# Three channel tiles of the second SSD half projected within the first half's scan, and the prompt tokens' last norm made within the sample's mixer

## The edit

In the first half's scan, the last 4 units per tile (units 4 to 15 of the prompt, 8 to 31 of the sample) each issue two of the eight matmuls of one projected tile of the second half, for channels 0 to 2, in PSUM bank 7; ScalarE copies a finished tile out one unit later, to a pad area of its own in the space of the second half's `yz`. From there on other users of the scan's spare banks rotate over two banks, not three. The second half projects channels 3 to 5 only. The norm of tile 0 moves: its squares and sums run between the sample's second-half projections, its modulation one feature block at a time in `ssd_out`. The sums of tile 1 stand after output block 3 of the second token tile, and those of tile 2 after the second pair of the second FFN.

```diff
+                self.ahead = 3
+                self.pad2 = view(sb, MA.base + MA.off - NCK * 1024, self.ahead * self.PADN, BF16)
+                self.pads = [[self.padv[:, j, :] for j in range(6)] for _ in range(2)]
+                self.pads[1][0:self.ahead] = [self.pad2[:, j * self.PADN:(j + 1) * self.PADN] for j in range(self.ahead)]
+                self.ahead_tiles = [(j, tl) for j in range(self.ahead) for tl in range(self.NTL)]
+                self.ahead_slot = 4 * NCK - 4 * len(self.ahead_tiles)
...
+        rstd_ahead = cst[:, 128:640]
+        sq_ahead = MIX[1].xcX.rearrange("p j (h t) -> p (j h) t", h=2)
# TensorE, ffn
+                    if (i, b, jj, t) == (2, 0, 1, 0):
+                        norm_sums(2, 2, sq8)
# TensorE, ssd
-                    ssd_project(M, g, [(j, tl) for j in range(6) for tl in range(NTL)])
+                    ssd_project(M, g, [(j, tl) for j in range(M.ahead, 5) for tl in range(NTL)])
+                    if w == 1:
+                        norm_sums(2, 0, sq_ahead)
+                    ssd_project(M, g, [(5, tl) for tl in range(NTL)])
+                    e.wait_ge(*at("pad0", w, g))
...
-                def next_misc():
+                def next_misc(ui):
                     misc[0] += 1
-                    return (2, 3, 7)[misc[0] % 3]
+                    return (2, 3)[misc[0] % 2] if g == 0 and ui >= M.ahead_slot else (2, 3, 7)[misc[0] % 3]
+
+                def project_ahead(n):
+
+                    j, tl = M.ahead_tiles[n // 4]
+                    wj = M.ssd_weights(1, j)
+                    if n % 4 == 0:
+                        e.wait_ge(*slots.landed(("X", w, 1)))
+                        ahead[0] = begin("xc", w, 1, j, tl, bank=7)
+                    for k in (n % 4 * 2, n % 4 * 2 + 1):
+                        ins = e.matmul(ahead[0], wj[:, k, :], hT[:, k, M.tok(tl)], start=(k == 0), stop=(k == 7))
+                    if n % 4 == 3:
+                        ins.then_inc(*inc("f_xc", w, 1, j, tl))
...
                     if ui + 2 < len(M.units):
                         st_A(M.units[ui + 2])
+                    if g == 0 and ui >= M.ahead_slot:
+                        project_ahead(ui - M.ahead_slot)
# TensorE, ssd_out
-                        if w == 1 and (tl, m) in ((0, 5), (1, 0)):
-                            norm_sums(2, tl, sq8)
+                        if w == 1 and (tl, m) == (1, 3):
+                            norm_sums(2, 1, sq8)
# TensorE, before the second FFN
-            norm_sums(2, 2, sq8)
# ScalarE, ssd
-                    ssd_pad(M, g, [(j, tl) for j in range(6) for tl in range(NTL)])
+                    for j in range(M.ahead, 6):
+                        if w == 1:
+                            norm_squares(2, 0, sq_ahead, range(3 * (j - 3), min(3 * (j - 2), 8)))
+                        ssd_pad(M, g, [(j, tl) for tl in range(NTL)])
+                    if w == 1:
+                        norm_rstd(2, 0)
...
+                    n = ui - M.ahead_slot
+                    if g == 0 and n > 0 and n % 4 == 0 and n // 4 <= len(M.ahead_tiles):
+                        j, tl = M.ahead_tiles[n // 4 - 1]
+                        e.wait_ge(*at("f_xc", w, 1, j, tl))
+                        e.copy(M.pad_at(1, j, tl), M.rows(banks.of("xc", w, 1, j, tl))).then_inc(*inc("pad", w, 1, j, tl))
# ScalarE, after the mixers' halves
-                    if w == 1 and tl == 0:
-                        norm_squares(2, 0, sq8)
...
                 if w == 1:
-                    norm_rstd(2, 0)
-            norm_apply(2, 0)
-            norm_mod(2, 1)
+                    for m in range(8):
+                        norm_apply(2, 0, (m,))
+                        if m % 2 == 1:
+                            odd_tile(1, m)
+            norm_squares(2, 1, sq8)
+            norm_rstd(2, 1)
+            norm_apply(2, 1)
             norm_mod(2, 2)
# VectorE, ssd_out
+                        if w == 1 and tl == 0:
+                            norm_scale(2, 0, (m,))
+                        if w == 1 and tl == 1 and m >= 4:
+                            norm_scale(2, 1, (2 * m - 8, 2 * m - 7))
...
-                        if w == 1 and (tl, m) == (0, 7):
-                            norm_scale(2, 0)
-                        if w == 1 and (tl, m) == (1, 0):
-                            norm_scale(2, 1)
```

More of the change, by code:

```diff
@@ L404, in conv_channel, with pad_at @@
                 return (g * 4 + j) if j < 4 else (8 + g if j == 4 else 10 + g)
-            def pad_at(self, j, tl, dy=0, dx=0):
+            def pad_at(self, g, j, tl, dy=0, dx=0):
                 if self.is2d:
-                    pv = self.padv[:, j, :].rearrange("p (r w) -> p r w", r=18)
+                    pv = self.pads[g][j].rearrange("p (r w) -> p r w", r=18)
                     return pv[:, 8 * tl + 1 + dy:8 * tl + 9 + dy, 1 + dx:65 + dx]
-                pv = self.padv[:, j, :].rearrange("p (s w) -> p s w", s=2)
+                pv = self.pads[g][j].rearrange("p (s w) -> p s w", s=2)
                 return pv[:, :, 1 + dx:257 + dx]
@@ L470, in program @@
         mod_after_out = lambda i, m: 15 + m if i == 0 and m < 3 else None
-        rstd_of = lambda i, t: rstd0[t] if i == 0 else rstd[(3 * i + t) % 2]
+        rstd_of = lambda i, t: rstd0[t] if i == 0 else rstd_ahead if (i, t) == (2, 0) else rstd[(3 * i + t) % 2]
+        ln_of = lambda i, t: rstd_ahead if (i, t) == (2, 0) else lnv
+        rstd_ahead = cst[:, 128:640]
+        sq_ahead = MIX[1].xcX.rearrange("p j (h t) -> p (j h) t", h=2)
         tmp_of = lambda i, n: tmp0[n % 5] if i == 0 else tmp[n % 3]
@@ L672, in ssd_project @@
                 for j, tl in tiles:
-                    if tl == 0 and j in (0, 4):
-                        e.wait_ge(*slots.landed(("X" if j == 0 else "BC", M.w, g)))
+                    if tl == 0 and j in (0, 3, 4):
+                        e.wait_ge(*slots.landed(("X" if j < 4 else "BC", M.w, g)))
                     bk = begin_front("xc", M.w, g, j, tl)
@@ L697, in ssd @@
                         bk = begin("cv", w, g, j, tl)
-                        acc(M.rows(bk), [(M.diag[j % 2][:, ti, :], M.pad_at(j, tl, ky - 1, kx - 1))
+                        acc(M.rows(bk), [(M.diag[j % 2][:, ti, :], M.pad_at(g, j, tl, ky - 1, kx - 1))
                                          for ti, (ky, kx) in enumerate(M.taps)]).then_inc(*inc("f_cv", w, g, j, tl))
@@ L723, in ssd @@
                     ins.then_inc(*inc("f_cb", w, g, c4))
-                misc = [0]
-                def next_misc():
+                misc, ahead = [0], [None]
+                def next_misc(ui):
                     misc[0] += 1
-                    return (2, 3, 7)[misc[0] % 3]
+                    return (2, 3)[misc[0] % 2] if g == 0 and ui >= M.ahead_slot else (2, 3, 7)[misc[0] % 3]
[9 more added lines that the diff above has]
+                        ins.then_inc(*inc("f_xc", w, 1, j, tl))
                 def st_A(u):
@@ L741, in st_A, with from_states @@
                     ins.then_inc(*inc("f_bb", w, g, u))
-                def from_states(c):
+                def from_states(ui, c):
                     gc = slice(c * 128, (c + 1) * 128)
@@ L747, in from_states @@
                         e.wait_ge(*at("Sst", w, g, d, c))
-                        e.matmul(begin(kind, w, g, c, bank=next_misc()), CT[:, gc], M.Sstore[d][:, c, :],
+                        e.matmul(begin(kind, w, g, c, bank=next_misc(ui)), CT[:, gc], M.Sstore[d][:, c, :],
                                  start=True, stop=True).then_inc(*inc("f_" + kind, w, g, c))
@@ L758, in states_across @@
                             continue
-                        bk = begin("str", w, g, d, c, bank=next_misc())
+                        bk = begin("str", w, g, d, c, bank=next_misc(i))
                         for q in range(4):
@@ L767, in recur @@
                             e.wait_ge(*at("xw", w, g, si, d, i))
-                            bk = begin("rec", w, g, si, d, i, bank=next_misc())
+                            bk = begin("rec", w, g, si, d, i, bank=next_misc(i))
                             for q in range(4):
@@ L799, in ssd @@
                     for c_ in M.at_slot(ui, 0):
-                        from_states(c_)
+                        from_states(ui, c_)
             def ssd_out(M):
@@ L884, in act_prog, with norm_squares @@
         def act_prog(e):
-            def norm_squares(i, t, sq):
+            def norm_squares(i, t, sq, ks=range(8)):
                 if t > 0:
                     e.wait_ge(*at("f_ss", i, t - 1))
-                for k in range(8):
+                for k in ks:
                     if i == 0 and k % 4 == 0:
@@ L896, in norm_rstd, with norm_apply @@
                 e.wait_ge(*at("f_ss", i, t))
-                e.activation(lnv, banks.of("ss", i, t), AF.Ln, bias=EPS, scale=1.0 / D).then_inc(*inc("rs_ln", i, t))
+                e.activation(ln_of(i, t), banks.of("ss", i, t), AF.Ln, bias=EPS, scale=1.0 / D).then_inc(*inc("rs_ln", i, t))
```

(38 more changed lines are left out.)

## The program it belongs to

```python
h = _rmsnorm(x, norm_ffn1) * (1 + sc1) + sh1
x = x + 0.5 * g1 * _swiglu(h, ffn1_w_in, ffn1_w_out)
h = _rmsnorm(x, norm_mix) * (1 + sc2) + sh2
m, sg, ss = _mixer(h, lw, gla_h0, ssd_h0, rows)
x = x + g2 * m
h = _rmsnorm(x, norm_ffn2) * (1 + sc3) + sh3
x = x + 0.5 * g3 * _swiglu(h, ffn2_w_in, ffn2_w_out)
# in _mixer, the SSD part:
xbc = silu(_dwconv_grid(xbc, conv_w, conv_b, rows))     # xbc is a slice of h @ w_in
xs, bm, cm = split(xbc)
y_f, ss_f = _ssd_scan(xs, dt_f, a_f, bm, cm, h0_f)      # y_b: the same on flipped tokens
y = _rmsnorm((y_f + flip(y_b) + xs * d_skip) * silu(z), ssd_norm_w)
out = concatenate([o_gla, y]) @ w_out
```

## Baseline

| what | us |
|---|---|
| three runs | 1615.32, 1617.14, 1661.63 |
| median | 1617.14 |
| the profiled execution's own time | 1617.26 |
| its span on the slowest core (cores 1605.3 to 1615.7) | 1615.7 |
| TensorE busy / VectorE busy / ScalarE busy | 1409.0 / 661.7 / 647.3 |
| share of the chain that ended last: TensorE / VectorE / ScalarE / issue | 70% / 10% / 7% / 7% |

### One profiled run, no edit

How to read it: one execution, slowest core, us unless ns; L and a number is a source line. 1 busy time by engine, 2 the same in 40 slices (tenths; PEclk the granted TensorE clock), 3 DMA queues, 4 the chain that set the end, 5 groups by cost and what they waited for, 6 DMA issues and landing times.

```text
span 1615.7 us, 25691 instructions; the slowest of 8 cores (1605.3 to 1615.7 us)
## 1 busy us (share of the span) xinstructions
PE 1409.0 (87%) x8866; PEld 735.8 (46%) x8866; DVE 661.7 (41%) x1311; ACT 647.3 (40%) x1460; POOL 205.3 (13%) x202
## 2 busy tenths in 40 slices
PE   3689999999977888698888997798668999999997
PEld 3344444444434454444444445445443444444444
DVE  2411112111466564756665328715855221221124
ACT  2811111100666465536776146536737111111035
POOL 1110111110112120211111102004000000000000
PEclk9799999999988999899999999999988999999998
DMA  9939766695476861353333512010404333334503
GB/s 227 150 40 126 104 92 91 82 114 54 46 89 84 126 105 27 51 66 47 47 47 53 73 32 41 2 27 1 54 1 53 50 51 49 43 33 49 54 1 157
DMA packets 186706, 106.61 MB, mean 66 GB/s; under 512 B 77629, under 2 KB 183382, under 8 KB 186582
## 3 DMA queue, kind: packets, MB, share of 16 engines
q0 software_dynamic: 172320, 85.24, 42.3%
q1 hardware_dynamic: 14262, 19.73, 3.8%
HBM read 179.70 MB, written 10.49 MB: 118 GB/s over the span
## 4 chain that ended last, share of the span: by engine, by line
PE 70%; DVE 10%; ACT 7%; issue 7%; DMA 4%; SPq 1%; POOL 1%; DVEq 0%; ACTq 0%; POOLq 0%
PE PS L491 64%; DVE SB L1366 2%; DMA SB<-ffn_w_in 2%; ACT SB L1027 2%; DMA SB<-xin 2%; DVE SB L1377 2%; DVE SB L1405 1%; PE PS L507 1%; PE PS L761 1%; DMA y<-SB 1%; DVE SB L1159 1%; DVE SB L1281 1%; SPq L1640 1%; POOL SB L1567 1%; ACT SB L961 1%
## 5 line engine op out<-in xcount | busy, mean ns | idle before, releaser
L491 PE MATMUL PS<-SB 128*128 128x512 bf16 (+4 forms) x6140 | 1161.9, 348 | 60.1 <-DVE SB L1425 14.5
L491 PEld LDWEIGHTS PS<-SB 128*128 128x128 bf16 x6140 | 540.9, 100 | 654.1 <-issue 102.0
L1172 DVE TENSOR_TENSOR SB<-SB,PS 128x512 bf16<-128x512 f32 x132 | 90.5, 687 | 371.8 <-PE PS L491 363.4
L919 ACT ACTIVATE SB<-PS 128x512 f32<-128x512 f32 x132 | 78.5, 597 | 376.6 <-PE PS L491 376.5
L1165 DVE SCALAR_TENSOR_TENSOR SB<-PS,SB 128x512 f32<-128x512 f32 x96 | 71.7, 751 | 212.8 <-PE PS L491 212.8
L1027 ACT ACTIVATE SB<-PS,SB 128x128 f32<-128x128 f32 x384 | 108.4, 374 | 29.3 <-DVE SB L1405 25.5
L893 ACT ACTIVATE SB<-SB 128x512 bf16<-128x512 f32 x96 | 53.3, 618 | 160.9 <-DVE SB L1165 160.9
L1540 POOL DMA_DIRECT2D SB<-ffn_w_in x44 | 38.7, 885 | 466.5 <-PE PS L491 364.2
L1405 DVE TENSOR_TENSOR SB<-SB 128x512 bf16<-128x512 f32 x96 | 66.8, 706 | 20.8 <-ACT SB L1027 20.0
L1159 DVE TENSOR_TENSOR SB<-SB 128x512 f32<-128x512 f32 x96 | 60.8, 687 | 28.0 <-ACT SB L899 27.7
L1540 POOL DMA_DIRECT2D SB<-w_in x52 | 46.2, 898 | 188.2 <-PE PS L491 188.2
(11 more groups left out here) (149 smaller groups left out, 1148.4 us busy)
## 6 DMA issues: line engine op xcount, KB each, us to landing
SB<-ffn_w_in POOLq DMA_DIRECT2D x44, 512.0 KB, 8.2
SB<-w_mod POOLq DMA_DIRECT2D x18, 1024.0 KB, 13.5
SB<-ffn_w_out POOLq DMA_DIRECT2D x16, 704.0 KB, 8.4
SB<-w_in POOLq DMA_DIRECT2D x16, 512.0 KB, 8.0
SB<-w_in POOLq DMA_DIRECT2D x8, 1024.0 KB, 9.6
SB<-w_out POOLq DMA_DIRECT2D x8, 1024.0 KB, 9.7
SB<-xin SPq DMA_DIRECT2D x12, 512.0 KB, 20.2
SB<-w_in POOLq DMA_DIRECT2D x24, 256.0 KB, 6.5
```

The lines of the kernel that those rows point to most:

```text
L491: ins = e.matmul(out, lhsT, rhs, start=(i == 0), stop=(i == last))
L919: e.activation(tmp[n % 3], banks.of("g", i, b, jj, t), AF.Silu).then_inc(*inc("sgt", i, b, jj, t))
L1172: e.tensor_tensor(actT[:, 2 * b + jj, t * 512:(t + 1) * 512], tmp[n % 3], banks.of("u", i, b, jj, t), ALU.mult).then_inc(*inc("actT", i, b ...
```

## A guess before measuring

The prediction took TensorE to bound most of the kernel, but in the first half's scans it waits for ScalarE and VectorE. Terms: 8.7 + 5.5 + 6 - 9, about 11 us less, so 1606 us, range 1595 to 1617.

## Measured

New time over old: 0.9896, so faster.

The changed kernel takes 1600.21 us (median of four runs, 1599.63 to 1600.62), against 1619.14 us for the kernel before (median of four runs too). The ratio is 0.9896, with a 95% interval of 0.9881 to 0.9911, so about 17 us are gone; the run of before at 1661.63 us, in which some cores had a lower granted clock, is in the median but not in the ratio. The profiled execution took 1599.63 us, its span is 1598.1 us on the slowest core (1587.7 to 1598.1).

A forecast was written before the change was run, and what follows sets the result against it.

The forecast's parts named there:

- the scans' cost: In the first half's scans: two added matmuls in each of 36 units and nine ScalarE copies cost 9 us, 1 per tile.
- the prompt's gain: In the prompt's second half: three channel tiles removed from the chain save about 5.5 us.
- the norm part's gain: Behind the sample's mixer: the 6.4 us wait for squares goes, sums shorten or move; net about 6 us after a new stall.
- The sample's second half: There, six tiles removed from the chain save 10.4 us, less 1.7 us of norm sums that come there: 8.7 us.
- the new wait for ScalarE's first SiLU: In the FFN: ScalarE makes two norms before its first SiLU, TensorE fills its eight banks earlier and stalls 4 to 5 us.
- The way to a slower kernel: Scan pays every matmul (15.5) and copy (5.4), FFN stall drops the clock (3 to 4): about 1621 us; over 2% slower: 0.01.

## Afterwards

### Why the prediction was right in direction and range, and which terms were off

The forecast was 1606 us, about 11 us less, range 1595 to 1617; measured were 1600.21 us, about 17 us less. **The main cause of the gain is that three channel tiles per token tile were projected in time in which TensorE waited for VectorE inside the first half's scan, at almost no cost to the scan.** With this part alone the kernel took 0.9877 of the time before; with the norm part alone it took 1.0016. Of the forecast's four terms one came near, and that by luck, and three were mis-sized: the scans' cost was put 8.9 us too high and the prompt's gain 2.5 us too low, and against these the norm part's gain 5.4 us too high. That their sum came within 6 us of the result is in part such cancelling.

- **The scans' cost, 9 us, was the largest error.** The forecast priced each moved tile at 1 us for its matmuls and ScalarE's copy in the loop. The first half's scans, which carry the nine tiles, took 27.1 us (prompt) and 68.1 us (sample), against 26.6 and 68.5: 0.1 us in all. Plain added matmuls, two per unit without copies, left them at 26.7 and 68.3 us. The step that failed is the one from "ScalarE stands in the loop" to "so its extra work is paid". VectorE was busy 39.7 of 49 us, TensorE's unit ends on its product, and TensorE's idle time ahead of that fell from 42.2 to 29.1 us over the four scans. ScalarE had idle time too: ahead of the exponentials it fell from 29.3 to 24.6 us, while the nine copies take some 5.4 us.
- **The prompt's second half, 5.5 us, measured 8.0.** The stretch is the one between its two scans. The three tiles taken out are 5.2 us at full clock. The forecast read 0.27 us per matmul in the chain and did not ask what would become of that for the tiles that stay. It was TensorE at 1.2 GHz after a sparse scan end. With 72 matmuls added to the scans of the kernel before, as work that saves nothing, this stretch was 3.2 us shorter, and the clock stood at 1.00 where it had been at 0.50. Of the 3.2 us, 0.6 to 1.0 us are a wait for a PSUM bank that also went.
- **The sample's second half, 8.7 us, measured 9.4, but by errors that cancelled.** With the projections moved and every norm left where it was, it is 14.4 us: 10.4 us of tiles, and 4.0 us of a bank wait and of the clock. With the same projections and the old order of the PSUM banks, only 0.7 us of the 4.0 were left; with the new order of the banks and nothing else, the stretch fell by 1.5 us. The moved norm takes 5.0 us back, not the 1.7 us of its sums, as the sums wait for squares that ScalarE makes between its copies of the projected tiles.
- **The norm part, behind the mixer, was to bring 6 us and measured 0.6.** There the wait of 6.4 us and the slow sums did go, and the new wait for ScalarE's first SiLU was foreseen at 4 to 5 us and measured 5.1. Missing from the sum was the clock: it falls in that wait, and 59 matmuls behind it took 0.266 us each. With the norm of the last token tile computed for 8 of its 512 tokens the wait was 1.2 us, the matmuls took 0.219 us, and 6.4 us of this stretch were gone. The 0.6 us even include the 1.7 us of tile 0's sums, which are made earlier now. The norm part gained nothing: the kernel with it alone was 2.6 us slower.
- **Not in the forecast at all:** in unchanged code the stretch from the prompt's last scan to the sample's first took 1.9 us more and the sample's second scan 0.9 us more. Both were longer in every kernel tried, also with the banks alone shifted (by 2.9 and 0.5 us). Which wait or clock phase makes them was not isolated; each is read from one execution, and the stretch to the very first scan, unchanged too, came out 1.6 us shorter.

The way to a slower kernel that the forecast named, with every matmul and copy paid in the scan, did not come about. Its other half, the clock falling in the new wait, did.

### What to carry to other kernels

In a loop that another engine paces, look for the idle time of the engine that you want to load and for what releases it, and move work there from a stretch in which that engine is never idle: here 15.6 us of matmuls went into two such loops for 0.1 us. Read the granted clock behind each wait that you remove or make, since a wait shortened by 3.9 us gave 6.4 us, and more matmuls ahead of a stretch made it 3.2 us shorter without saving any work, most of it by the clock. Look also at which bank the first tile of a stage gets, as fewer tiles, or a rotation over fewer banks, change that for all that follows. When one engine comes to serve two chains in a row (two norms ahead of the first SiLU), work out when its first result on the other chain is wanted, not only the wait that goes.

### What the runs showed of the hardware

- 72 matmuls more in the scans, 15.6 us of TensorE work, left the time where it was (0.9989, 0.9974 to 1.0005). In the prompt of the kernel before, TensorE was busy 0.95 of 2 us at the scan's end, none of the pauses just before was longer than 1.1 us, and its granted clock fell to 0.50 for nearly 7 us; with the added matmuls it was busy 1.75 of 2 us and the clock stayed at 1.00.
- A wait and the clock can hide each other. A bank wait of 2.0 us, cut alone to 0.8 us, gave 1.5 us; more matmuls in the scan alone gave nothing in the same place; both together gave 4.0 us beyond the tiles taken out, as only then did the clock stay up.
- ACTIVATEs of eight columns on ScalarE are not free: eight of them in a row took 2.38 us, against 5.75 us for eight of 512 columns.
